# Gated linear attention: queries before gate rows, gate rows between the recurrence's steps, low-rank gate from split halves

## What was changed

The unit order puts the two query units ahead of the four gate-row units. The low-rank product takes 24 matmuls on split halves of x and of `w_g1` and stands ahead of the keys. The gate rows of r are projected in eight pieces (unit s, block b), of which the first stands ahead of the transposes of the decayed keys and the other seven behind them, between the chunk steps. The readout of block 1 is written to `bank[2]` instead of `bank[1]`. The output of block 0 is turned before the last gate piece, that of block 1 inside `close`, and `close` now takes all four output units for block 0 and then all four for block 1. ScalarE and VectorE follow in their order. The core of the diff:

```diff
                 w = ins["b_w_in"][0]
                 units_rows(w, D, D)
                 units_cols(w, 512, 2)
+                units_cols(w, 0, 2)
                 units_rows(w, D, 2 * D)
-                units_cols(w, 0, 2)
                 units_rows(ins["b_w_o"][0], D)
...
-        began = {"a0": [2, 3], "a1": [2, 3], "c": [2, 3], "x": [1, 2, 3]}
+        began = {"b": [0, 1, 2, 3], "a0": [2, 3], "a1": [2, 3], "c": [2, 3], "x": [1, 2, 3]}
...
-                if not done:
-                    clear(*range(base, base + 4))
+                begun = set() if not done else {0, 1}
+
+                def begin(b):
+                    if b not in begun:
+                        begun.add(b)
+                        clear(base + 2 * b, base + 2 * b + 1)
...
                 left = [[s for s in tail if (s, b) not in done] for b in range(NB)]
                 for c in range(2):
                     for s in left[0]:
+                        if second and c == 1 and s == left[0][-2]:
+                            second()
+                        begin(0)
                         ready(s, 0)
                         rows(u0 + s, source(s)[0], 0, source(s)[1], psums[0], s == 0, s == total - 1, [(st, "acc", 0, c)] if s == left[0][-1] else [], [c])
...
+                        begin(1)
                         ready(s, 1)
...
                 opening(st, xT, lambda b, q: x_ready(st, b, q), lambda: hand_on(before[st], 1), lambda c: act_step)
+                clear(4)
+                e.wait_ge(*act_step.at((st, "g1")))
+                e.wait_ge(*dve_step.at((st, "g1")))
+                for k in range(KD):
+                    for i, (w, ai) in enumerate(((m.g1_hi, 0), (m.g1_hi, 1), (m.g1_lo, 0))):
+                        mm = e.matmul(half(4)[0:16, 0:S], w[:, k, :], xT[ai][:, k, :], start=k == 0 and i == 0, stop=k == KD - 1 and i == 2)
+                mm.then_inc(*psum_full.next((st, "low")))
+                emptied[4] = [(dve_step, (st, "low"))]
...
-                clear(4)
-                e.wait_ge(*gla_full.at("all"))
-                e.wait_ge(*dve_step.at((st, "xf")))
-                xf = work[:, :, :].rearrange("p b d -> p (b d)").rearrange("p (t n) -> p t n", n=S)
-                for k in range(KD):
-                    mm = e.matmul(half(4)[0:16, 0:S], m.g1[:, k, :], xf[:, k, :], start=k == 0, stop=k == KD - 1)
-                mm.then_inc(*psum_full.next((st, "low")))
-                emptied[4] = [(dve_step, (st, "low"))]
-                for i in range(2):
-                    half_F(u0 + 5, i, xT, 0, 1)
-                emptied[1] = [(act_step, (st, "k", 1))]
                 e.wait_ge(*dve_step.at((st, "low")))
                 clear(6, 7)
                 for h in range(4):
                     mm = e.matmul(bank[3][:, 256 * h:256 * h + 256], m.g2[:, h * P:(h + 1) * P], m.low[:, :], start=True, stop=True)
                 mm.then_inc(*psum_full.next((st, "gate")))
                 emptied[6] = emptied[7] = [(dve_step, (st, "gate"))]
-                clear(0, 1, 2, 3)
-                for s in range(4):
-                    for b in range(NB):
-                        rows(u0 + 6 + s, xT, b, 2 * s, acc[b], s == 0, s == 3,
-                             ([("unit", u0 + 6 + s)] if b else []) + ([(st, "r", b)] if s == 3 else []))
-                for k in range(4):
-                    emptied[k] = [(act_step, (st, "r", 1))]
                 for i in range(2):
-                    half_F(u0 + 10, i, xT, 0, 0)
-                emptied[0] = [(act_step, (st, "q", 0))]
-                half_F(u0 + 11, 0, xT, 0, 1)
+                    half_F(u0 + 5, i, xT, 0, 1)
+                emptied[1] = [(act_step, (st, "k", 1))]
+                for c in range(2):
+                    for i in range(2):
+                        half_F(u0 + 6 + c, i, xT, 0, 2 + c)
+                    emptied[2 + c] = [(act_step, (st, "q", c))]
+
+                def gate_rows(s, b):
+                    if s == 0:
+                        clear(2 * b, 2 * b + 1)
+                    rows(u0 + 8 + s, xT, b, 2 * s, acc[b], s == 0, s == 3,
+                         ([("unit", u0 + 8 + s)] if b else []) + ([(st, "r", b)] if s == 3 else []))
+                    if s == 3:
+                        emptied[2 * b] = emptied[2 * b + 1] = [(act_step, (st, "r", b))]
+
+                gate_rows(0, 0)
                 e.wait_ge(*dve_step.at((st, "k_dec")))
...
                     if n % 2 == 0:
-                        clear(2 * b, 2 * b + 1)
+                        clear(4 * b, 4 * b + 1)
                     e.wait_ge(*dve_step.at((st, "state", n)))
                     for h in range(4):
-                        mm = e.matmul(bank[b][at_rows, 256 * h:256 * h + 256], m.qT[:, h, n * CH:(n + 1) * CH], m.state[:, n % 2, h, :],
+                        mm = e.matmul(bank[2 * b][at_rows, 256 * h:256 * h + 256], m.qT[:, h, n * CH:(n + 1) * CH], m.state[:, n % 2, h, :],
                                       start=True, stop=True)
                     mm.then_inc(*psum_full.next((st, "read", n)))
-                    emptied[2 * b] = emptied[2 * b + 1] = [(dve_step, (st, "scaled", b))]
-
+                    emptied[4 * b] = emptied[4 * b + 1] = [(dve_step, (st, "scaled", b))]
+
+                def o_turn(b):
+                    turn(work[:, b, :], (st, "o", b), (6, 7), KD, [[(dve_step, (st, "normed", b, c))] for c in range(2)])
+
+                gate_rows(1, 0)
+                gate_rows(2, 0)
                 chunk_kv(0)
                 chunk_kv(1)
-                half_F(u0 + 11, 1, xT, 0, 1)
-                emptied[1] = [(act_step, (st, "q", 1))]
+                gate_rows(3, 0)
+                gate_rows(0, 1)
                 readout(0)
                 chunk_kv(2)
+                gate_rows(1, 1)
                 readout(1)
                 chunk_kv(3)
+                gate_rows(2, 1)
                 readout(2)
                 readout(3)
-                for b in range(NB):
-                    turn(work[:, b, :], (st, "o", b), (4 + 2 * b, 5 + 2 * b), KD, [[(dve_step, (st, "normed", b, c))] for c in range(2)])
+                o_turn(0)
+                gate_rows(3, 1)
 
                 def ready(s, b):
-                    e.wait_ge(*x_lo_full.at(((st, "o", b), 1)))
-                close(st, xT, ready)
+                    e.wait_ge(*x_lo_full.at(((st, "o", b), s // 2)))
+                close(st, xT, ready, second=lambda: o_turn(1))
...
+                e.wait_ge(*gla_full.at("all"))
+                e.activation(m.g1_hi[:, :, :], m.g1[:, :, :], ACT.Copy).then_inc(*act_step.next((st, "g1")))
                 opening_units(st, evacuate)
-                for c in range(2):
+
+                def k_out(c):
                     e.wait_ge(*psum_full.at(("unit", u0 + 4 + c)))
                     e.activation(m.kT[:, 2 * c:2 * c + 2, :], half(c).rearrange("p (m n) -> p m n", n=S), ACT.Copy).then_inc(*act_step.next((st, "k", c)))
-                    hi_to(u0 + 8 + c)
+
+                def q_out(c):
+                    e.wait_ge(*psum_full.at(("unit", u0 + 6 + c)))
+                    e.activation(m.qT[:, 2 * c:2 * c + 2, :], half(2 + c).rearrange("p (m n) -> p m n", n=S), ACT.Copy, scale=P ** -0.5).then_inc(*act_step.next((st, "q", c)))
+
+                def r_out(b):
+                    e.wait_ge(*psum_full.at((st, "r", b)))
+                    for c in range(2):
+                        r = e.activation(m.rs[:, b, 512 * c:512 * c + 512], acc[b][c], ACT.Silu)
+                    r.then_inc(*act_step.next((st, "r", b)))
+
+                def squares(b):
+                    o = bank[2 * b][:, :].rearrange("p (h e) -> p h e", h=4)
+                    w3 = work[:, b, :].rearrange("p (h e) -> p h e", h=4)
+                    e.wait_ge(*psum_full.at((st, "read", 2 * b + 1)))
+                    for h in range(4):
+                        sq = e.activation(w3[:, h, :], o[:, h, :], ACT.Square, accum_out=stats[:, b, h:h + 1])
+                    sq.then_inc(*act_step.next((st, "squares", b)))
+
+                k_out(0)
+                hi_to(u0 + 8)
                 e.wait_ge(*dve_step.at((st, "abs")))
                 e.activation(m.t1[:, :, :], m.t1[:, :, :], ACT.Exp, scale=-1.0).then_inc(*act_step.next((st, "exp abs")))
                 e.wait_ge(*act_step.at((st, "exp abs")))
                 e.activation(m.t1[:, :, :], m.t1[:, :, :], ACT.Ln, bias=1.0).then_inc(*act_step.next((st, "softplus")))
-                hi_to(u0 + 10)
+                k_out(1)
+                hi_to(u0 + 9)
+                q_out(0)
                 tot = m.z[:, :, :].rearrange("p h (n c) -> p h n c", c=CH)
                 e.wait_ge(*dve_step.at((st, "cums")))
                 e.activation(m.dec[:, :, :], tot[:, :, :, CH - 1], ACT.Exp).then_inc(*act_step.next((st, "decay")))
@@ -1115,33 +1160,21 @@
                         sl = slice(n * CH, (n + 1) * CH)
```

(88 more changed lines are left out.)

## The program it belongs to

```python
q, k, v, r = jnp.split(x @ w_in, [512, 1024, 2048], axis=-1)
log_a = jax.nn.log_sigmoid((x @ w_g1) @ w_g2 + b_g) / 16.0        # w_g1: 1024 x 16, w_g2: 16 x 512
# 4 heads; 4 chunks of 64 rows; q scaled by 128 ** -0.5
cum = jnp.cumsum(log_a, axis=2)
total = cum[:, :, -1:]
k_dec = k * jnp.exp(total - cum)
chunk_kv = jnp.einsum('bnchk,bnchv->bnhkv', k_dec, v)
chunk_decay = jnp.exp(total[:, :, 0])
state = dec[..., None] * state + kv                               # scanned over the 4 chunks
o = jnp.einsum('bnchk,nbhkv->bnchv', q, states)
o = rms_norm(o, g_norm).reshape(b, s, 1024) * jax.nn.silu(r)
return o @ w_o
```

## The kernel as it stood

| what | value |
|---|---|
| median of three runs | 1964.23 us (1964.18 to 1964.86) |
| profiled execution, own time | 1965.97 us |
| its span | 1964.2 us |
| TensorE matmul busy | 1900.7 us (97%) |
| TensorE weight load busy | 1644.9 us (84%) |
| VectorE busy | 1264.1 us (64%) |
| ScalarE busy | 902.0 us (46%) |
| GpSimd busy | 46.6 us (2%) |
| mean granted TensorE clock | 0.99 |
| moved by DMA | 345.96 MB, 176 GB/s |

### Its profile

How to read it: one execution, slowest core, us unless ns; L and a number is a source line. 1 busy time by engine, 2 the same in 40 slices (tenths; PEclk the granted TensorE clock), 3 DMA queues, 4 the chain that set the end, 5 groups by cost and what they waited for, 6 DMA issues and landing times.

```text
span 1964.2 us, 27258 instructions
## 1 busy us (share of the span) xinstructions
PE 1900.7 (97%) x11310; PEld 1644.9 (84%) x11310; DVE 1264.1 (64%) x1797; ACT 902.0 (46%) x1394; POOL 46.6 (2%) x66
## 2 busy tenths in 40 slices
PE   8999999979999998999999999999999999999998
PEld 5978887859888897988897988888888988888886
DVE  3666766646774677675655776577646867547763
ACT  3744443633443464443365444344436555445442
POOL 0000000000000000000000000000000001000000
PEclk9999999989999998999999999999999999999999
DMA  8636555534655733655563655466547345626651
GB/s 257 216 122 212 181 188 166 181 107 164 200 180 187 227 130 125 219 186 181 187 219 128 193 193 189 133 221 188 192 147 241 100 143 177 225 87 204 193 191 66
DMA packets 243840, 345.96 MB, mean 176 GB/s; under 512 B 9133, under 2 KB 207405, under 8 KB 243718
## 3 DMA queue, kind: packets, MB, share of 16 engines
q1 hardware_dynamic: 242704, 343.52, 53.5%
q10 hardware_dynamic: 918, 0.63, 0.1%
q0 software_dynamic: 96, 0.08, 0.0%
HBM read 343.07 MB, written 1.13 MB: 175 GB/s over the span
## 4 chain that ended last, share of the span: by engine, by line
PE 69%; DVE 6%; ACT 1%; issue 1%; POOL 1%; DVEq 0%; POOLq 0%; ACTq 0%
PE bank L423 28%; PE bank L536 15%; PE bank L404 12%; PE bank L534 9%; DVE w_lo L1306 2%; PE bank L533 2%; PE bank L437 1%; PE bank L627 1%; PE bank L592 1%; DVE xT L1311 0%; PE bank L581 0%; DVE stats L1367 0%; ACT w_hi L919 0%; PE bank L869 0%; PE bank L884 0%
## 5 line engine op out<-in xcount | busy, mean ns | idle before, releaser
L1306 DVE TENSOR_TENSOR w_lo<-w_raw,w_hi 128x1024 fp32r<-128x1024 f32 x610 | 718.3, 1220 | 386.4 <-ACT w_hi L919 386.3
L919 ACT ACTIVATE w_hi<-w_raw 128x1024 fp32r<-128x1024 f32 x610 | 610.7, 1051 | 535.6 <-PE bank L423 291.8
L536 PE MATMUL bank<-xT,w_hi 128*128 128x512 f32 x1512 | 538.8, 396 | 0.0
L534 PE MATMUL bank<-xT,w_lo 128*128 128x256 f32 x1728 | 446.4, 279 | 0.0
L534 PEld LDWEIGHTS bank<-xT,w_lo 128*128 128x128 f32 x1728 | 325.7, 188 | 18.7
L536 PEld LDWEIGHTS bank<-xT,w_hi 128*128 128x128 f32 x1512 | 283.7, 188 | 58.4
L423 PE MATMUL bank<-w_hi,xT 128*128 128x256 f32 (+2 forms) x1280 | 301.8, 327 | 8.3 <-DVE w_lo L1306 7.5
L404 PE MATMUL bank<-xT,w_hi 128*128 128x256 f32 x1536 | 287.0, 288 | 2.1 <-ACT b_silu_r L1123 2.1
L404 PEld LDWEIGHTS bank<-xT,w_hi 128*128 128x128 f32 x1536 | 242.1, 194 | 12.5 <-issue 6.8
L423 PEld LDWEIGHTS bank<-w_hi,xT 128*128 128x128 f32 x1280 | 217.1, 191 | 34.8 <-DVE w_lo L1306 7.4
L404 PE MATMUL bank<-xT,w_lo 128*128 128x256 f32 x768 | 218.9, 285 | 0.0
(11 more groups left out here) (288 smaller groups left out, 2016.3 us busy)
## 6 DMA issues: line engine op xcount, KB each, us to landing
w_raw<-ffn_w_gate_up SPq DMA_DIRECT2D x88, 1024.0 KB, 5.1
w_raw<-ffn_w SPq DMA_DIRECT2D x66, 1024.0 KB, 5.3
w_raw<-ffn_w_down SPq DMA_DIRECT2D x44, 1024.0 KB, 4.9
w_raw<-a_w_qkv SPq DMA_DIRECT2D x24, 1024.0 KB, 6.1
w_raw<-w_in SPq DMA_DIRECT2D x18, 1024.0 KB, 5.3
w_raw<-b_w_in SPq DMA_DIRECT2D x12, 1024.0 KB, 5.2
w_raw<-c_w_qkv SPq DMA_DIRECT2D x12, 1024.0 KB, 5.3
w_raw<-a_w_o SPq DMA_DIRECT2D x8, 1024.0 KB, 4.9
```

Source lines behind the costliest of these rows:

```text
L534: e.matmul(half(bk)[:, 0:S], w[1][:, t, cols], xT[0][:, t, :], start=False, stop=False)
L536: mm = e.matmul(half(bk), w[0][:, t, cols], xT_both[:, :, t, :], start=False, stop=t == tiles - 1)
L919: e.activation(w_hi[u % SPLIT_SLOTS][:, sl], raw[u % RAW_SLOTS][:, sl], ACT.Copy).then_inc(*w_hi_full.next((u, k)))
L1306: e.tensor_tensor(l, raw[u % RAW_SLOTS][:, sl], h.bitcast(F32), ALU.subtract).then_inc(*w_lo_full.next((u, k)))
```

## On the chip

Change in run time: -0.54%.

| kernel | median | lowest to highest | runs |
|---|---|---|---|
| before | 1964.27 us | 1964.18 to 1964.86 us | 4 |
| changed | 1954.7 us | 1950.29 to 1955.51 us | 4 |

The medians lie 9.6 us apart. The ratio of the two kernels is put at 0.9946, with a 95% interval of 0.9934 to 0.9959, which is 10.6 us less: faster, by half a per cent. The profiled execution of the changed kernel took 1955.4 us, with a span of 1953.6 us. In a later repeat, beside three of its variants, the same program took 1949.2 us (1947.71 to 1951.74) against 1964.07 us, a ratio of 0.9926 (0.9912 to 0.9941). Why the two differ by 5.5 us is a part of what follows.

A forecast was written before the change was run, and what follows sets the result against it. TensorE was taken to set the pace in the gated mixer, busy 96.3 of 109.6 us. Sum: 1964.2 - 19.2 + 3 + 3.4 = 1951.4 us, predicted as 1951 us, range 1946 to 1958 us.

The forecast's parts named there:

- All idle time and all lost clock of the mixer: TensorE in the gated mixer: 13.3 us idle, 5.3 us lost clock and 0.6 us shrink the stage by 19.2 us.
- 3 us that stay: Mixer waits expected to remain, some 3 us: decayed keys arriving about when needed, last output unit split after last gate rows.
- The clock comes back with the waits: Mixer, readouts and transposes behind waits: clock shortfall about 6.6 us, 5.3 us counted lost, following the waits.
- The low-rank product from halves: Mixer: vector sum and its 1.06 us wait removed; 3.61 us of matmuls become 24 short ones, about 2.9 us.
- the bad outcome: Mixer: ScalarE and VectorE deliver late, interleaved pieces wait, clock falls; 19.2 us given back, 1967 us; chance of slower 0.02.
- 3.4 us of new waiting in the next stage: Next stage: only one unit split ahead of hand-over; VectorE's splits at 465.65 and 470.87 us feed one unit earlier, about 3.4 us.
- The rest of the kernel stays: Outside the mixer and next stage: the sum has no term for any change in time.

## Looking back

### Why the prediction was right

The forecast was 1951 us, within 1946 to 1958; measured were 1954.7 us at first and 1949.2 us in a later repeat. The main cause of the gain is that work which nobody was waiting for (seven of the eight pieces of gate rows, and the output product of block 0) was put into TensorE's waits in the recurrence and the output. With a smaller gain from the low-rank product, that took 18.45 us from the mixer, between the transposes of block 1 in its opening and those of block 0 at its end. It is shown by undoing the parts: with the eight gate-row pieces together ahead of the recurrence the stretch from the mixer's opening to the hand-over in the next stage was 8.8 us longer, with the output product no longer block by block 4.3 us longer, with both 12.6 us; the low-rank product alone brought 2.0 us to the kernel before. 12.6 + 2.0 = 14.6 of 14.8 us net. How the 12.6 us divide is less sure than their sum: in those variants ScalarE and VectorE kept the order of the changed kernel, which suits the interleaved work. The sum stands without them, as the kernel before with the low-rank product alone, in its own order throughout, is 12.8 us longer in that stretch than the changed one.

Point by point:

- **All idle time and all lost clock of the mixer, 19.2 us, less 3 us that stay.** Right, and slightly too careful. The forecast for the mixer was -16.2 us, measured were -18.45. Idle time fell from 13.3 to 1.2 us and busy time from 96.3 to 90.0, of which 0.8 us are the shorter low-rank product and 5.5 the clock (forecast 5.3). The mis-sized term is the 3 us that were to stay: 1.2 stayed, nearly all of it the late split of the last output unit (1.09 us), which I had named. The decayed keys came without any wait.
- **The clock comes back with the waits.** Right. The granted clock of the mixer went from 0.94 to 1.00, and the transposes of block 1's output, at the lower clock behind a wait of 4.44 us before, took 1.04 instead of 1.94 us. With the output product no longer block by block, the granted clock was 0.50, which is 1.2 GHz of 2.4, at the end of a wait of 6.91 us and in the 5 us behind it; 2 us of matmuls later it was 1.00 again. That agrees with what the Trainium skill, in "TensorE: Matmul & The Clock Gate", section "What's actually happening", says: the gate throttles by default and activity releases it.
- **The low-rank product from halves, 3.61 to about 2.9 us, and its wait of 1.06 us gone.** Right: 24 matmuls took 2.8 us, and alone this part was worth 1.99 us, which no later wait took back. (The sum had 0.6 us for the product where its own numbers make 0.7, and 1967 us for the bad outcome where they make 1967.6; neither matters.)
- **3.4 us of new waiting in the next stage.** Right: 3.69 us, with waits of 1.09 and 2.09 us, at the two splits named, those of the next stage's second and third unit. With one more unit split ahead of the hand-over the stage took 10.88 us as before the change, and the kernel 1946.67 us.
- **The rest of the kernel stays.** Not so in the first profile, and this is the term that the sum did not have. The net gain of 14.76 us, larger than the 12.8 us forecast, met a start of the mixer that was 4.94 us late, because the first stage had waited 2.52 us for keys and run at a clock of 0.91 between 60 and 80 us. The same program in the repeat began the mixer 0.24 us earlier than before the change and gained 17.3 us in its profile: 14.8 in the stretch, 0.2 ahead of it and 2.3 behind it, where nothing was changed. So the first median lies 3.7 us over the forecast by a late start less a sum that was 2 us too careful; that the two partly cancelled is luck. The second lies 1.8 us under it. That is what the sum was short of, but the untouched parts differ by as much from one profile to the next, so no more can be read from it. That three of the first four runs (1954.01 to 1955.51 us) had this late start and the fourth (1950.29 us) had not is likely from the one that was profiled, but was not shown.

The feared other outcome, fixed programs of ScalarE and VectorE that deliver each piece late, did not come in the changed kernel. It can be seen in a variant: with the gate rows together and the output together, VectorE still had two splits of 2.35 us each ahead of block 1's normalised output, as suits the interleaved work, and TensorE waited 9.51 us for it, against 4.44 us in the kernel before.

### What to carry to other kernels

Where one engine waits in a serial chain, look for independent work that stands ahead of the chain only by habit, and count as its price what it holds: buffers that come free later, and the splits or loads queued behind them. Here that price was 3.7 us in the next stage, and moving one split by one place took all of it away (2.5 us in the medians). Judge such a change by the stretch between two fixed events in the trace, not by the total alone: the stretch repeated to 0.03 us while the total moved by 5 us.

### What was not expected of the hardware

- One program has two starts. TensorE transposed block 1 in the opening of the mixer at 342.94 us in one profile and at 337.76 us in another, with the difference made in the first attention stage. Weights issued 2.15 us later ended in 5.2 us: TensorE was 3.7 us late after its wait of 2.52 us for the keys, and 5.2 us late after the slower clock behind it. Of the eight profiles, two had the late start (342.94 and 342.23 us), the other six lay between 337.76 and 338.51 us.
- A wait of 2.13 us in the kernel before was already followed by a lower clock: matmuls that came every 0.12 us came every 0.21 us from 396.9 to 400.2 us, at a granted clock of 0.50. A wait of 2.09 us in the next stage of the changed kernel was followed by none (1.00 from 449.6 to 461.6 us). A wait need not be long for its length to understate its cost, and two of one length need not cost the same.
- Each of the four loads of ScalarE's function table in the mixer took 1.28 us. The Trainium skill, in "ScalarE: Activation LUTs", section "What ACT_TABLE_LOAD costs", has 1283 ns for the load, which agrees; the further drain of 1380 ns that it adds does not show here, as in the kernel before one load began at 377.75 us and its activation at 379.05.
